# Value products of attention in halves of 64 stationary columns, and gate sums and query input moved between the projections

**Profile.** One profiled execution on the slowest core, in us unless ns is written; L12 is line 12 of the kernel. 1 busy time (PEld: TensorE's weight loads), 2 busy tenths in 40 slices (PEclk: granted clock), 3 DMA queues, 4 the chain that ended last, 5 costly groups with the idle time before them and its releaser, 6 DMA issues. The chain is left out here.

```text
span 1871.4 us, 29754 instructions
## 1 busy us (share of the span) xinstructions
PE 1770.6 (95%) x9964; PEld 1221.1 (65%) x9964; DVE 913.1 (49%) x2041; ACT 717.1 (38%) x1854; POOL 695.4 (37%) x799
## 2 busy tenths in 40 slices
PE   6999999998998899999999899999998999999994
PEld 3444444676444788888887546468546888888882
DVE  5687754697133463434434522057444634434347
ACT  0443200475024454454443401044235444444541
POOL 1332300165122675455453410300145855554540
PEclk9999999999999899999999899999998999999997
DMA  9865567742006799999995503100237999999964
GB/s 336 306 242 190 191 205 245 256 153 64 22 23 240 252 332 353 330 326 325 326 328 137 203 30 135 58 1 1 74 129 289 323 330 330 320 334 349 336 165 166
DMA packets 170257, 409.54 MB, mean 219 GB/s; under 512 B 37652, under 2 KB 45188, under 8 KB 170164
## 3 DMA queue, kind: packets, MB, share of 16 engines
q1 hardware_dynamic: 132724, 337.77, 50.3%
q0 software_dynamic: 37440, 70.56, 15.1%
HBM read 394.23 MB, written 79.75 MB: 253 GB/s over the span
## 5 line engine op out<-in xcount | busy, mean ns | idle before, releaser
L1317 ACT ACTIVATE arena<-psum,lncol 128x128 f32<-128x128 f32 x1024 | 370.7, 467 | 415.9 <-PE psum L815 415.9
L837 PE MATMUL psum<-arena 128*128 128x128 f32 x4096 | 500.3, 278 | 0.0
L837 PEld LDWEIGHTS psum<-arena 128*128 128x128 f32 x4096 | 477.6, 192 | 1.0 <-issue 1.0
L1852 DVE COPY arena<-arena 128x1 f32 (+1 forms) x128 | 19.7, 154 | 462.5 <-PE psum L837 462.5
L849 PE MATMUL psum<-arena 128*128 128x512 f32 x512 | 241.1, 593 | 0.7 <-DVE arena L1870 0.7
L2231 POOL DMA_INDIRECT expert_sum<-arena,idx x124 | 198.9, 1604 | 39.9 <-issue 39.2
L1870 DVE SCALAR_TENSOR_TENSOR arena<-psum,arena 128x512 f32<-128x512 f32 x256 | 181.9, 743 | 15.1 <-PE psum L849 14.8
L815 PEld LDWEIGHTS psum<-ident,arena 128*128 128x128 f32 x1024 | 122.1, 143 | 73.7 <-issue 64.3
L2202 POOL TENSOR_TENSOR passed<-ones 128x1 f32<-128x1 f32 x252 | 50.1, 199 | 301.7 <-DVE arena L1870 290.2
L2218 POOL DMA_INDIRECT arena<-h_rows,idx x128 | 139.8, 1093 | 19.3 <-issue 4.1
L815 PE MATMUL psum<-ident,arena 128*128 128x128 f32 x1024 | 136.9, 277 | 7.6 <-DMA arena<-h_rows,idx 6.5
(11 more groups left out here) (285 smaller groups left out, 2294.8 us busy)
## 6 DMA issues: line engine op xcount, KB each, us to landing
arena<-in_moe_w_dram SPq DMA_DIRECT2D x384, 512.0 KB, 6.0
arena<-in_ada_w_dram SPq DMA_DIRECT2D x38, 1024.0 KB, 5.2
arena<-in_ssm_w_in_dram SPq DMA_DIRECT2D x9, 2048.0 KB, 11.6
arena<-in_ada_w_dram SPq DMA_DIRECT2D x5, 2048.0 KB, 10.5
arena<-in_ssm_w_out_dram SPq DMA_DIRECT2D x4, 2048.0 KB, 8.9
expert_sum<-arena SPq DMA_DIRECT2D x4, 2048.0 KB, 16.0
arena<-expert_sum SPq DMA_DIRECT2D x16, 512.0 KB, 5.6
arena<-in_kv_ada_w_dram SPq DMA_DIRECT2D x4, 1024.0 KB, 5.9
```

The source lines that it names most:

```text
L837: mm = pe.matmul(psum[:, b, 0:P], w[:, k, :], xeT[u % 2][:, k, :], start=(k == 0), stop=(k == KC - 1))
L1317: ins = act.activation(xeT[u % 2][:, k, :], psum[:, b, P * j:P * j + P], ACT.Identity, scale=h_scale(l, k), bias=h_shift(l, k))
```

**Old kernel.**

| | us |
|---|---|
| time, median of 3 runs | 1876.52 (1871.69 to 1878.6) |
| the profiled execution's own time | 1873.19 |
| its span | 1871.4 |
| TensorE (PE) busy | 1770.6 (95%) |
| VectorE (DVE) busy | 913.1 (49%) |
| ScalarE (ACT) busy | 717.1 (38%) |
| value products L1042, 320 instructions, busy | 46.6 |
| scores L1020, 128 instructions, busy | 16.4 + 13.0 + 9.6 + 6.3 |
| transposes of probabilities L1029, 160 instructions, busy | 27.9 |
| query projection L1003, 128 instructions, busy | 55.2 |

**Computes.**

```python
def shared_kv(x_a, cond, kv_ada_w, kv_ada_b, kv_w, kv_fb):
    u = modulate(x_a, shift, scale)
    proj = u @ kv_w                                   # 1024 keys, 1024 values, 16 gates
    log_f = jax.nn.log_sigmoid((proj[..., 2 * D_MODEL:] + kv_fb).astype(F32))
    cum_f = jnp.cumsum(log_f, axis=1)
    return k, v, jnp.moveaxis(cum_f, 2, 1)

def forgetting_attention(h, w_q, w_o, k, v, cum_f):   # 16 heads of 64, 4 query blocks of 128
    q = (h @ w_q).reshape(bsz, L, ATTN_HEADS, ATTN_HEAD_DIM)
    for i in range(L // Q_BLOCK):
        q0, q1 = i * Q_BLOCK, (i + 1) * Q_BLOCK
        logits = jnp.einsum('bqhd,bkhd->bhqk', q[:, q0:q1], k[:, :q1]).astype(F32) * scale
        logits = logits + cum_f[:, :, q0:q1, None] - cum_f[:, :, None, :q1]
        p = jax.nn.softmax(jnp.where(mask, logits, -jnp.inf), axis=-1)
        outs.append(jnp.einsum('bhqk,bkhd->bqhd', p, v[:, :q1]))
    return jnp.concatenate(outs, axis=1).reshape(bsz, L, D_MODEL) @ w_o
```

**Change tried.** The value products of a head are made together, one head behind, each as two products of 64 stationary columns (64 queries) by the head's own 64 value columns, written to the lower and the upper 64 partitions of the bank. The transposed probabilities of a whole head are kept, twice, in the 20 KB behind X where HT was, and the query input goes to a buffer QH of its own. Gate sums follow the first block of key columns, their turning the second; the query input is turned between the tiles of the value block vw1. A head's scores wait only for the query copy of its own pair of heads. VectorE finishes a head (`head_out`) two units later than before. The rows of the layer norm ahead of attention move to other addresses, and the load of g1 waits until they are used. Core of the diff:

```diff
+        QH = view(80, KC, S)
-        probT = [view(187 + 2 * i, T, P) for i in range(2)]
+        probT = [view(16 + 5 * i, T * (T + 1) // 2, P) for i in range(2)]
+        def blocks_of(i):
+            return slice(i * (i + 1) // 2, (i + 1) * (i + 2) // 2)
-        rsum = sb("rsum", [P, 2, T])
+        rsum = sb("rsum", [P, 3, T])
 # TensorE, behind each of the two blocks n of key columns
+                    if n == 0:
+                        pe.wait_ge(logf_ready, 1)
+                        ps = claim(7)
+                        for t in range(T):
+                            for u in range(t + 1):
+                                mm = pe.matmul(ps[:, AH * t:AH * (t + 1)], (upper if u == t else ones)[:, :],
+                                               logf[:, u, :], start=(u == 0), stop=(u == t))
+                        fill(mm, 7, "cumf")
+                    else:
+                        until_drained(pe, "cumf")
+                        ps = claim(7)
+                        for t in range(T):
+                            mm = pe.transpose(ps[0:AH, tok(t)], cumf[:, t, :], ident[:, :])
+                        fill(mm, 7, "cumfT")
+
+                def turn_next(t):
+                    for half in range(2):
+                        b = 4 + half
+                        ps = claim(b)
+                        for j in range(4):
+                            k = 4 * half + j
+                            mm = pe.transpose(ps[:, P * j:P * j + P], X[:, t, P * k:P * k + P], ident[:, :])
+                        fill(mm, b, ("qhT", t, half))
 # value blocks, tile t of block n
                         fill(mm, b, ("v", n, t))
+                        if n == 1:
+                            turn_next(t)
 ...
-                turn("qhT", X, lambda t: None)
 # query projection
-                            mm = pe.matmul(ps[:, :], w[:, k, P * j:P * j + P], HT[:, k, :],
+                            mm = pe.matmul(ps[:, :], w[:, k, P * j:P * j + P], QH[:, k, :],
 ...
                 for j in range(KC):
-                    until_drained(pe, ("qT", j))
                     until_drained(pe, ("kT", j))
 # scores_of(n)
+                    if i == 0:
+                        until_drained(pe, ("qT", h // 2))
 ...
-                def weigh(n):
-                    h, i = divmod(n, T)
-                    until_drained(pe, ("pT", n))
+                def weigh(h):
+                    for i in (T - 2, T - 1):
+                        until_drained(pe, ("pT", T * h + i))
                     b = 6 + h % 2
-                    if i == 0:
-                        claim(b)
-                    ps = psum[:, b, :]
-                    for j in range(i + 1):
-
-                        pair = slice(P * (h // 2), P * (h // 2) + P)
-                        mm = pe.matmul(ps[:, tok(i)], probT[n % 2][:, j, :], vtok[:, j, pair],
-                                       start=(j == 0), stop=(j == i))
-                    if i == T - 1:
-                        fill(mm, b, ("o", h))
+                    ps = claim(b)
+                    own = slice(HD * h, HD * h + HD)
+                    for i in range(T):
+                        for j in range(i + 1):
+                            for half in (slice(0, HD), slice(HD, P)):
+                                mm = pe.matmul(ps[half, HD * i:HD * i + HD], probT[h % 2][:, blocks_of(i).start + j, half],
+                                               vtok[:, j, own], start=(j == 0), stop=(j == i))
+                    fill(mm, b, ("o", h))
 ...
                     turn_probs(n)
-                    if n:
-                        weigh(n - 1)
-                weigh(NU - 1)
+                    if n % T == 1 and n > T:
+                        weigh(n // T - 1)
+                weigh(AH - 1)
 # VectorE, move_probs(n)
-                    dve.tensor_copy(probT[n % 2][:, 0:i + 1, :], ps[:, 0:P * (i + 1)].rearrange("p (a b) -> p a b", b=P)
+                    if h >= 2:
+                        until_filled(dve, ("o", h - 2))
+                    dve.tensor_copy(probT[h % 2][:, blocks_of(i), :], ps[:, 0:P * (i + 1)].rearrange("p (a b) -> p a b", b=P)
 # VectorE, head_out(h) and where it stands
-                    own = ps.rearrange("p (a b) -> p a b", a=T)[:, :, HD * (h % 2):HD * (h % 2) + HD]
+                    own = ps[:, 0:T * HD].rearrange("p (a b) -> p a b", a=T)
 ...
-                    if n % T == 1 and n > T:
+                    if n % T == 3 and n > T:
                         head_out(n // T - 1)
```

More of the change, by code:

```diff
@@ L107, in trunk @@
         otok = view(80, T, D)
+        QH = view(80, KC, S)
         causal = view(112, S)
-        cumfT = [view(114 + 2 * i, S) for i in range(2)]
+        cumfT = [view(114, S), view(140, S)]
+        lnrow_kv = [view(136, D), view(116, D)]
         lower = [view(175 + 2 * i, S) for i in range(3)]
         prob = [view(181 + 2 * i, S) for i in range(3)]
-        probT = [view(187 + 2 * i, T, P) for i in range(2)]
+        probT = [view(16 + 5 * i, T * (T + 1) // 2, P) for i in range(2)]
+        def blocks_of(i):
+            return slice(i * (i + 1) // 2, (i + 1) * (i + 2) // 2)
         OWN_HALF = (slice(0, HD), slice(HD, P))
@@ L1097, in move_modulated, with move_normed @@
                                bias=mod[:, shift + k:shift + k + 1]).then_inc(drained[MARK[("hT0", k)][0]], 1)
-            def move_normed(name, t, half, n):
+            def move_normed(name, t, half, n, dst):
                 ps = until_filled(act, (name, t, half))
@@ L1102, in move_normed @@
                     k = 4 * half + j
-                    ins = act.activation(HT[:, k, TILES[t]], ps[:, P * j:P * j + P], ACT.Identity,
+                    ins = act.activation(dst[:, k, TILES[t]], ps[:, P * j:P * j + P], ACT.Identity,
                                          scale=ucol[:, n, k:k + 1], bias=ucol[:, n + 1, k:k + 1])
@@ L1109, in move_u @@
                 for half in range(2):
-                    move_normed("uT", t, half, 0)
+                    move_normed("uT", t, half, 0, HT)
             def until_first(half):
@@ L1372, in attention @@
                 for n in range(1, 3):
[L1373 to L1378, removed]
+                    for t in range(T):
+                        if t % 2 == 0:
+                            ps = until_filled(act, ("v", n, t))
+                            act.activation(vtok[:, t, V_FROM[n]:V_FROM[n] + V_COLS[n]], ps[:, 0:V_COLS[n]], ACT.Copy
+                                           ).then_inc(drained[MARK[("v", n, t)][0]], 1)
+                        if n == 1:
+                            move_normed("qhT", t, 0, 2, QH)
                 for j in range(0, KC, 2):
@@ L1389, in soften @@
                         until_filled(act, ("pT", n - 3))
-                    if i == 0 and h >= 2:
-                        until_drained(act, ("o", h - 2))
+                    if i == 0 and h >= 3:
+                        until_drained(act, ("o", h - 3))
                     nk = P * (i + 1)
                     act.activation(prob[n % 3][:, 0:nk], lower[n % 3][:, 0:nk], ACT.Exp, scale=-1.0, bias=mx[:, n % 4:n % 4 + 1],
-                                   accum_out=rsum[:, h % 2, i:i + 1]).then_inc(prob_ready, 1)
+                                   accum_out=rsum[:, h % 3, i:i + 1]).then_inc(prob_ready, 1)
                 for n in range(AH * T):
@@ L1990, in attention @@
                     dve.tensor_copy(kT[1][HD:P, j, :], ps[HD:P, :]).then_inc(drained[MARK[("kT", j)][0]], 1)
[L1991 to L1997, removed]
+                    if j == 3:
+                        ps = until_filled(dve, "cumf")
+                        dve.tensor_copy(cumf[:, :, :].rearrange("p a b -> p (a b)"), ps[:, 0:T * AH]
+                                        ).then_inc(drained[7], 1)
                 ps = until_filled(dve, "cumfT")
@@ L2000, in attention @@
                 dve.tensor_scalar(cumfT[1][0:AH, :], ps[0:AH, :], -1.0, None, ALU.mult).then_inc(drained[7], 1)
[L2001 to L2006, removed]
+                for n in range(1, 3):
+                    for t in range(T):
+                        if t % 2:
+                            ps = until_filled(dve, ("v", n, t))
+                            dve.tensor_copy(vtok[:, t, V_FROM[n]:V_FROM[n] + V_COLS[n]], ps[:, 0:V_COLS[n]]
+                                            ).then_inc(drained[MARK[("v", n, t)][0]], 1)
+                        if n == 1:
+                            ps = until_filled(dve, ("qhT", t, 1))
+                            for k in range(4, KC):
+                                ins = dve.tensor_scalar(QH[:, k, TILES[t]], ps[:, P * (k - 4):P * (k - 3)],
+                                                        ucol[:, 2, k:k + 1], ucol[:, 3, k:k + 1], ALU.mult, ALU.add)
+                            ins.then_inc(drained[MARK[("qhT", t, 1)][0]], 1)
                 for j in range(1, KC, 2):
@@ L2033, in head_out @@
                     dve.wait_ge(prob_ready, T * h + T)
```

(14 more changed lines are left out.)

**Effect.** Run time went down by 1.1%.

The time fell from 1877.56 us (median of 4 runs, 1871.69 to 1879.04) to 1856.18 us (median of 4, 1854.33 to 1857.8): a ratio of 0.9892, 95% interval 0.9868 to 0.9915, that is 16 to 25 us less. The kernel before has one run more here than in the 1876.52 us given ahead.

The account below looks back on a forecast made before the run. The prediction took TensorE to set the pace in the heads, busy for all 5.50 us of each. Its terms, 8 + 4 + 2 - 0.5 = 13.5 us gained, gave 1863 us, range 1856 to 1870.

Parts of the forecast that it names:

- TensorE's need: In the heads: 40 small products cost 1.35 us, 0.15 us goes on changing forms, TensorE needs about 4.8 us a head.
- VectorE's share: In the heads: VectorE lacks transposed blocks during the 40 instructions; 5.0 us a head, 0.5 us gained, 8 us over 16.
- the case in which the change would have lost: In the heads: VectorE keeps 1.49 us waiting and idles during products; 6.86 us a head, 1893 us; chance of slower 0.05.
- Gate sums and query input: From 1160.00 to 1170.16, TensorE busy 7.15 of 10.16 us: 6.2 us of instructions stay, about 4 us go.
- The wait for the query copies: Before the first score TensorE waits 3.09 us for the last query copies; 2 us of it go.
- What the prediction kept back for VectorE's last two copies: Before the first maximum VectorE must still finish two copies, so only 2 us of the 3.09 us wait go.
- The end: At the end of the heads the last head's products stand together: 0.5 us lost.

**Why the prediction was right, and where it fell short.**

The main cause of the gain is that value products of 64 stationary columns overlap when neighbours use different halves of the array, in a stretch where TensorE alone sets the pace. A head's products fell from 2.2 us to 1.31, the head from 5.50 to 4.76 us, and the stretch of the 16 heads from 89.63 to 79.18 us. With all 128 stationary columns back and everything else left as changed, a head took 5.49 us, the stretch 90.49 and the kernel 1867.56 us. With the same products sorted by half, so that neighbours alternate only in the middle of the run, a head took 5.75 us.

The forecast was 1863 us, range 1856 to 1870, and the time came out at 1856.18: the direction held, and the range too, but only by 0.2 us. The gain was forecast as 13.5 us and measured as 21.4, of which the traces find 17.7 in the changed stretches: the forecast's terms were some 4 us small, and 3.7 us more lie outside them. Step by step:

- **TensorE's need.** The prediction took the price of an instruction, 0.034 us, from rows of the same form elsewhere in the kernel, put 0.15 us on changing from full products to halves and back, and came to about 4.8 us a head. Measured were 0.033 us and 4.76 us: right. No row stood behind the 0.15 us. Measured it is 0.2: the two transposes ahead of the products last 0.31 us (1252.78 to 1253.09), where they took 0.21 ahead of full products (1264.15 to 1264.36 in the kernel before), and the scores of 128 by 256 behind them 0.54 (1254.40 to 1254.94), where they took 0.43 (1264.59 to 1265.02). That the price was taken from a run with alternate halves mattered; products of the same half in a row take 0.057 us.
- **VectorE's share.** The prediction put the head at 5.0 us, as VectorE would get no transposed block while the 40 products run. That is the term that was mis-sized: the gain of a head was 0.73 us (5.49 to 4.76, start to start), not 0.5, so 11.7 us over 16 heads in place of 8. The timeline of VectorE after, during the products from 1253.09 to 1254.40 and just behind them, shows why:

```profile
1252.93 0.55 DVE L2038 CUSTOM_DVE_ANT_0 arena<-psum,arena 128x384 f32<-128x384 f32 x1
...
1253.41 0.28 DVE L2046 COPY arena<-psum 128x128 f32<-128x128 f32 x1
...
1253.61 0.68 DVE L2038 CUSTOM_DVE_ANT_0 arena<-psum,arena 128x512 f32<-128x512 f32 x1
...
1254.21 0.42 DVE L2046 COPY arena<-psum 128x256 f32<-128x256 f32 x1
...
1254.55 0.28 DVE L2038 CUSTOM_DVE_ANT_0 arena<-psum,arena 128x128 f32<-128x128 f32 x1
...
1255.46 0.56 DVE L2046 COPY arena<-psum 128x384 f32<-128x384 f32 x1 [0.62 <-PE psum L1045]
```

  VectorE has two copies and three maxima in hand, whose inputs were ready, and stands idle 0.62 us only behind the products. Over 1230 to 1285 us it waits for transposes 9.6 us in all, 0.83 us a head of 4.77; over 1235 to 1305 us of the kernel before it was 18.3 us, 1.44 us a head of 5.50 (waits after, then before: us in total, times, longest):

```profile
DVE arena L2046 <- PE psum L1045: 9.6, 23, 0.6
...
DVE arena L2026 <- PE psum L1029: 18.3, 38, 0.5
```

  So the case in which the change would have lost, VectorE keeping its 1.49 us of waiting and idling for the products besides, fell: the waiting was slack that followed from TensorE's pace, and it shrank with it.
- **Gate sums and query input.** Forecast 4 us, measured 3.91 (102.03 to 98.12 us): right. TensorE is busy 98.12 us of 98.12 there.
- **The wait for the query copies.** Forecast 2 us, measured 3.34 (58.27 to 54.93 us to the first score). The prediction took the whole 3.09 us before the first score for a wait for the query copies. In the kernel before, the last of them ended at 1226.76, and 1.67 us more passed before the first score:

```profile
1226.07 0.69 DVE L2010 TENSOR_SCALAR arena<-psum 64x512 f32<-64x512 f32 x1
...
1228.43 2.40 PE L1020 MATMUL psum<-arena 128*128 128x128 f32 x8 [3.09 <-issue]
...
1230.66 0.27 PE L1029 MATMUL psum<-ident,arena 128*128 128x128 f32 x1
```

  What filled the 1.67 us no run shows; after the change they are gone too. What the prediction kept back for VectorE's last two copies is there, but small. The first transpose of probabilities starts 2.61 us behind the first score (1217.76 to 1220.37), where it was 2.23 (1228.43 to 1230.66), so 0.4 of the 3.34 us is given back:

```profile
1220.37 0.27 PE L1045 MATMUL psum<-ident,arena 128*128 128x128 f32 x1
```

- **The end.** Forecast a loss of 0.5 us, as the last head's products stand together. The heads' stretch is 79.18 - 16 x 4.77 = 2.9 us longer than 16 heads at pace, before 89.63 - 16 x 5.49 = 1.8. Of that 1.1 us, 0.4 is the start just told, which leaves 0.7 for the end.

The two parts are separate: with the value products alone changed, and gate sums, query input and first score as before, the kernel took 1865.14 us, 0.9936 of before (0.9917 to 0.9955), and the heads' stretch was 78.80 us. So the products bring some 10.5 us and the rearrangement some 7, by the traces. The medians differ by 21.4 us, 3.7 more than these 17.7; no row of the changed stretches accounts for the rest, and 17.7 lies within the interval of 16 to 25 us.

The Trainium skill's page "TensorE: Matmul & The Clock Gate", section "LDWEIGHTS (loading the stationary operand)", gives the load of P stationary columns as about P / 1.2 ns; an estimate worked out from that is 107 ns for 128 columns and 53 for 64. The traces agree: 0.109 us an instruction with 128 stationary and 64 moving columns, 0.111 us with 128 moving ones, and 0.057 us with 64 stationary columns on the same half. So with 128 stationary columns the pace is that of the stationary side. At 64 by 64 both sides are equally wide, and these runs don't tell which of them sets the 0.057 us.

The Trainium skill's page "TensorEngine Tiling (Array Packing)", section "Key Properties", says that different tiles can load and multiply in parallel, and that a change of tiling mode drains TensorE. The traces agree with the first: 0.033 us an instruction in alternate halves against 0.057 sorted. They fit the second, as what stands on either side of a run of halves lasts about 0.1 us longer, but no run shows that this is a drain.

**What to carry to other kernels.**

Where TensorE sets the pace with small f32 products, count its stationary columns: here, cutting the moving columns alone from 128 to 64 gave nothing, and cutting the stationary ones as well to halves that alternate gave 0.9 us of 2.2 a head, of which changing to halves and back took 0.2. Keep such products in long runs, since four short runs of them lost the whole gain again (a head of 5.80 us against 5.49 before). A wait on an engine that only follows the pace of the bottleneck is slack and not a price: read whether it has work in hand while the bottleneck is elsewhere.

**What the runs showed of the hardware that was not expected.**

A run of halves has a price of its own: it took about 0.15 us and then 0.029 us an instruction, so an instruction costs more the shorter the run is, 0.065 us in a run of 4, 0.048 in one of 8, 0.042 in one of 12, 0.039 in one of 16 and 0.033 in one of 40. Entering and leaving a run cost TensorE about 0.1 us more each way.

The order alone of the same 40 instructions, alternate halves or sorted by half, made 1.31 us or 2.30 us of them. The experiment expected that, the prediction had no term for it. Sorted, halves are dearer than the 20 full instructions with the same moving columns (2.18 us).
